# Value projections of tiles 8 to 14 dealt out among the pooling steps of the first attention part

### Which function is being tuned?

```python
def branch_inputs(x, norm_gain, w_in, q_gain, k_gain):
    h = rmsnorm(x, norm_gain)
    z = h @ w_in                    # q | k | v | ag | pu | pg | ma | mp
    ...
    q = rmsnorm(q.reshape(B, N, N_HEADS, HEAD_DIM), q_gain)
    k = rmsnorm(k.reshape(B, N, N_KV_HEADS, HEAD_DIM), k_gain)
    v = v.reshape(B, N, N_KV_HEADS, HEAD_DIM)
    return q, k, v, ag, pu, pg, ma, mp
...
    # attention: a frame in chunk c reads chunks c-2, c-1, c (64 frames each)
    p = jnp.exp(logits - m)
    denom = jnp.sum(p, axis=-1, keepdims=True) + jnp.exp(s - m)
    out = jnp.einsum('...grqk,...kgd->...qgrd', (p / denom).astype(v.dtype), v)
...
    # pooling: trailing means over 2, 4, 8, 16 frames, minus the token
    mixed = (jnp.concatenate(means, axis=-1) - u.astype(jnp.float32)).astype(u.dtype)
    mixed = jnp.einsum('bngc,gcd->bngd', mixed.reshape(B, N, N_POOL_GROUPS, POOL_GROUP), pool_w)
    return mixed.reshape(B, N, POOL_WIDTH) * pool_scale
...
def merge(x, attn_o, ag, pool_o, pg, ma, mp, w_attn_br, w_pool_br, w_out):
    a = (attn_o * jax.nn.silu(ag)) @ w_attn_br
    p = (pool_o * jax.nn.silu(pg)) @ w_pool_br
    return x + (jax.nn.sigmoid(ma) * a + jax.nn.sigmoid(mp) * p) @ w_out
```

### What does the change do?

The values of tiles 8 to 14 are no longer projected in the chunk phases. They are steps of their own in the list of the first attention part, one behind every mix, one behind the first pre and one behind the third pool. The two value weight blocks are loaded into the ring a second time for them. The running count of that part now counts every entry of the list, mix and pre and the values too (32), where it counted pu and pool alone (15). The first PV of tile 8 waits until all seven are in SBUF.

```diff
--- before.py
+++ after.py
@@ -19,6 +19,8 @@
 CH = NTOK // NCH
 EPS = 1e-6
 RING = 8
+
+LATE_VALUES = range(8, 15)
 XS = 8
 
 GORDER = (3, 2, 1, 0)
@@ -108,7 +110,8 @@
                 for t in nxt[n - 2:n - 1]:
                     xb(t)
                 for t in NEW_TILES[c][n - 2:n - 1]:
-                    values(t)
+                    if t not in LATE_VALUES:
+                        values(t)
             for t in nxt[n:n + 1]:
                 step("xa", t)
         if c == 0:
@@ -206,9 +209,23 @@
             step(kind, *a)
         return kind != "th"
 
-    first = list(pool_parts(NG_GATES * NCH, (4 - NG_GATES) * NCH))
+
+    first, late = [], list(LATE_VALUES)
+    for p in pool_parts(NG_GATES * NCH, (4 - NG_GATES) * NCH):
+        first.append(p)
+        n_k = sum(k == p[0] for k, a in first)
+        if p[0] == "mix" or (p[0], n_k) in (("pre", 1), ("pool", 3)):
+            first.append(("v", (late.pop(0),)))
+
+    def first_step(kind, a):
+        if kind == "v":
+            step("v", a[0], 0, banks=[dense_bank()], blocks=[("v", 0, 1), ("v", 1, 1)])
+        else:
+            pool_step(kind, a, dense_bank)
+        return True
+
     later = list(early_parts())
-    n_one, n_two = sum(k in ("pu", "pool") for k, a in first), sum(k != "th" for k, a in later)
+    n_one, n_two = len(first), sum(k != "th" for k, a in later)
     taken = [0]
 
     def fill(upto, parts, do):
@@ -227,7 +244,7 @@
     def fill_at(x):
 
         if x <= 2 * n_first:
-            fill(n_one * x / (2 * n_first), first, lambda k, a: pool_step(k, a, dense_bank))
+            fill(n_one * x / (2 * n_first), first, first_step)
         else:
 
             fill(n_one + (n_two - 4) * (x - 2 * n_first) / (2 * (len(items) - n_first)), later, early_step)
@@ -236,7 +253,7 @@
     scores(items[0], 1)
     for n, item in enumerate(items):
         if n == n_first:
-            fill(n_one + 1, first, lambda k, a: pool_step(k, a, dense_bank))
+            fill(n_one + 1, first, first_step)
             step("early")
             taken[0] = n_one
         if n + 1 < len(items):
@@ -1023,7 +1040,7 @@
                     if u > 1:
                         e.wait_ge(emptied[b], u - 1)
                     for kc in range(8):
-                        wv = ring[:, number[("v", kc // 4, 0)] % RING, (kc % 4) * 256:(kc % 4 + 1) * 256]
+                        wv = ring[:, number[blocks[kc // 4]] % RING, (kc % 4) * 256:(kc % 4 + 1) * 256]
                         ins = e.matmul(pb[b][0:n, 0:256], lhsT=hT[:, kc, t0:t0 + n], rhs=wv, start=(kc == 0), stop=(kc == 7))
                     ins.then_inc(filled[b], 1)
                 elif kind == "gate":
@@ -1054,6 +1071,10 @@
                     t, sq, kb = a
                     q0, nq = item_shape(t, sq)
                     W = 4 * nq
+                    if a == (LATE_VALUES[0], 0, 0):
+
+                        for tv in LATE_VALUES:
+                            e.wait_ge(*gone(("v", tv, 0)))
                     (bo, uo), (bd, ud) = banks
                     if uo > 1:
                         e.wait_ge(emptied[bo], uo - 1)
```

### Where does the old version spend its time?

One profiled execution on the slowest core, in us unless ns is written; L12 is line 12 of the kernel. 1 busy time (PEld: TensorE's weight loads), 2 busy tenths in 40 slices (PEclk: granted clock), 3 DMA queues, 4 the chain that ended last, 5 costly groups with the idle time before them and its releaser, 6 DMA issues.

```text
span 711.5 us, 12251 instructions; the slowest of 8 cores (708.4 to 711.5 us)
## 1 busy us (share of the span) xinstructions
PE 655.2 (92%) x3868; PEld 345.9 (49%) x3868; DVE 296.2 (42%) x466; ACT 336.2 (47%) x596; POOL 172.0 (24%) x233
## 2 busy tenths in 40 slices
PE   3888889999999899987779999999999999999998
PEld 2444555455555455533223444444455555555554
DVE  3466644320014354456777455554632222122243
ACT  4577858953333233357766877776621111111100
POOL 4000011000036866330010132222323222333300
PEclk9999999999999999999987999999999999999999
DMA  9989875222210212130023534434379866654463
GB/s 207 238 226 102 142 141 84 30 31 45 34 28 15 46 30 46 26 50 1 0 31 72 75 59 61 67 61 67 60 157 194 175 159 142 124 109 68 70 186 145
DMA packets 36271, 64.10 MB, mean 90 GB/s; under 512 B 3665, under 2 KB 18193, under 8 KB 36210
## 3 DMA queue, kind: packets, MB, share of 16 engines
q0 software_dynamic: 17552, 31.27, 29.5%
q1 hardware_dynamic: 18656, 32.05, 16.8%
q10 hardware_dynamic: 2, 0.00, 0.0%
HBM read 82.39 MB, written 12.64 MB: 134 GB/s over the span
## 4 chain that ended last, share of the span: by engine, by line
PE 73%; ACT 9%; issue 7%; POOL 4%; DVE 3%; DMA 3%; ACTq 0%; SPq 0%; DVEq 0%; POOLq 0%
PE psum L973 61%; PE psum L1050 2%; ACT arena L737 2%; PE psum L1076 2%; PE psum L1080 2%; PE psum L1027 2%; DMA gp<-x 2%; PE psum L1066 2%; ACT ga L706 1%; POOL arena L641 1%; ACT ga L681 1%; POOL arena L645 1%; POOL arena L649 1%; DMA ring<-wts 1%; ACT arena L768 1%
## 5 line engine op out<-in xcount | busy, mean ns | idle before, releaser
L973 PE MATMUL psum<-hT,ring 128*128 128x416 bf16 x2000 | 375.3, 341 | 4.2 <-DVE hT L818 3.4
L973 PEld LDWEIGHTS psum<-hT,ring 128*128 128x128 bf16 x2000 | 193.4, 98 | 165.8 <-issue 20.0
L592 POOL DMA_DIRECT2D ring<-wts x116 | 63.7, 551 | 292.8 <-PE psum L973 283.6
L796 ACT ACTIVATE arena<-psum 128x416 bf16<-128x416 f32 x48 | 24.7, 517 | 121.9 <-PE psum L973 121.9
L737 ACT ACTIVATE arena<-psum 128x1024 bf16<-128x1024 f32 (+1 forms) x70 | 65.2, 932 | 17.8 <-PE psum L1050 15.1
L941 DVE SCALAR_TENSOR_TENSOR arena<-arena,psum 128x416 f32<-128x416 bf16 x48 | 28.2, 588 | 109.0 <-PE psum L973 109.0
L871 DVE TENSOR_TENSOR arena<-arena 128x1024 bf16<-128x1024 bf16 (+1 forms) x70 | 45.2, 649 | 52.8 <-ACT arena L737 37.6
L973 PE MATMUL psum<-ga,ring 128*128 128x416 bf16 x320 | 62.9, 339 | 0.8 <-DMA ring<-wts 0.8
L973 PE MATMUL psum<-gp,ring 128*128 128x416 bf16 x320 | 62.9, 339 | 0.0
L973 PE MATMUL psum<-qm,ring 128*128 128x416 bf16 x320 | 58.4, 339 | 0.0
L899 DVE TENSOR_TENSOR arena<-arena 128x860 f32<-128x860 f32 (+1 forms) x20 | 21.4, 1072 | 72.5 <-ACT arena L761 65.7
(11 more groups left out here) (84 smaller groups left out, 627.8 us busy)
## 6 DMA issues: line engine op xcount, KB each, us to landing
ring<-wts POOLq DMA_DIRECT2D x116, 256.0 KB, 4.6
gp<-x SPq DMA_DIRECT2D x16, 512.0 KB, 17.1
yT<-arena SPq DMA_DIRECT2D x28, 208.0 KB, 2.3
arena<-xT SPq DMA_DIRECT2D x6, 832.0 KB, 6.1
scr<-ga SPq DMA_DIRECT2D x1, 3072.0 KB, 33.3
arena<-scr SPq DMA_DIRECT2D x4, 512.0 KB, 6.6
pw_sb<-xT SPq DMA_DIRECT2D x6, 208.0 KB, 4.4
xrx<-xT SPq DMA_DIRECT2D x6, 208.0 KB, 6.1
```

What stands on the lines that cost most here:

```text
L592: e.dma_start(out=ring[:, i % RING, :], in_=wts[STORED.index((typ, j))]).then_inc(w_in[i % RING], 16)
L796: e.activation(out=th[:, n_m % 2, w, :], in_=pb[b][:, 0:CH], func=AF.Tanh, scale=0.5).then_inc(emptied[b], 1)
L973: ins = e.matmul(pb[b][:, 0:CH], lhsT=wb[:, kc, :], rhs=src[:, kc, cols(c)], start=(kc == 0), stop=(kc == 7))
```

### What were the times without the change?

| What | Value |
|---|---|
| Time, median of 3 runs | 718.86 us (713.97 to 719.65) |
| Profiled execution, its own time | 713.15 us |
| Its span on core 0 | 711.5 us (the cores: 708.4 to 711.5) |
| PE / PEld / DVE / ACT / POOL busy | 92% / 49% / 42% / 47% / 24% |
| Chain that ended last, by engine | PE 73%, ACT 9%, issue 7%, POOL 4%, DVE 3%, DMA 3% |
| Ring loads | 116 of 256.0 KB, 4.6 us to landing |

### What was expected?

The prediction took the kernel as bound by TensorE (92% busy). It summed -3.2 us (chunk phases), +1.2 (projections in attention) and -1.0 (clock) to -3.0 us, so 715.9 us, range 710.0 to 720.5.

### Faster or slower?

Change in run time: -1.4%.

| | Before | After |
|---|---|---|
| Time, median | 718.86 us (713.97 to 719.65, 3 runs) | 706.68 us (706.22 to 707.61, 4 runs) |
| Ratio, 95% interval | | 0.9861 [0.9836, 0.9887] |
| Same kernels, on a second chip | 715.29 us | 705.24 us, ratio 0.9856 [0.9819, 0.9893] |
| Span of the slowest core in the profile | 711.5 us | 706.0 us |
| Mean span of the 8 cores | 709.8 us | 703.0 us |

The kernel became 1.4% faster, about 10 us; 3 us had been forecast. The ratios, and the median of the kernel before in the first row, leave out executions disturbed by a slower state of the chip. (The profiled execution of before took 713.15 us, at the fast end of its runs, so the two profiles differ by less than the medians do.)

What follows compares the result with a forecast made beforehand.

Steps and rivals of the forecast that it cites:

- The projections cost a net 1.2 us in the attention part: Attention part: 6.1 us of moved projections mostly cover waits for the score exponential; +1.2 us in the sum.
- The new count helps because it leaves fewer items without TensorE work between their score steps: Attention part: six first halves empty with 15 filler steps, only three with 32 entries; no size of its own.
- VectorE might be overloaded by seven more evictions, and this could cost up to 6 us: Attention part: VectorE's queue makes the projections cost their full 6.1 us, giving 724 us; slower by over 1% had chance 0.05.
- 3.2 us are gained in the chunk phases: Chunk phases: five of seven removed projections lie on the chain, 4.4 us; with ScalarE near behind, 3.2 us counted as gained.
- 1.0 us comes back from the clock: Attention part: TensorE's clock falls to 0.67 at 370 to 380 us; with fewer gaps, 1 us counted as gained.

### Why was the prediction wrong?

The direction was right. The size was not: 715.9 us had been forecast with a range from 710.0, and 706.7 us was measured. The main cause of the gain is that in the attention part, from the first score matmul to the first exponential of the merge gates, TensorE got rid of more idle time than it took on in work. At full clock it did 5.9 us more work (54.25 us busy for 48.34) while its idle time fell from 20.7 to 10.8 us, and the part took 64.9 us instead of 68.9. The rest came from seven value projections fewer ahead of the part (2.2 to 2.6 us) and from a clock that no longer fell in it (1.7 us on the mean core).

- **The projections cost a net 1.2 us in the attention part.** This is the step that failed: at full clock the part got 4.0 us shorter. The step was worked out by taking, for each item, the larger of TensorE's fillers and the wait for the score exponential. It took some 5 us of these waits as filled, for 6.1 us of work, and that was about right: the waits put down to the exponential fell by 5.6 us (15.8 to 10.2), for 5.9 us of work. What it put at nothing is TensorE's waits for VectorE. They fell by 4.0 us (4.4 to 0.4), and VectorE stood in the sum as a cost only. (The names tell which engine came last in a wait, not which part of the change removed it; that is in the next point.) Nor did the sum price the new running count by itself, which had to carry much of the gain: with the new count and no projection moved the kernel took 710.2 us (0.9932 of before). Adding the projections in the part then cost next to nothing: with them computed in the chunk phases and again in the attention part the kernel took 711.03 us (0.9941), 0.8 us more, for about 6 us more matmul work (the fillers stand in other halves there too, and the two effects are not parted).
- **The new count helps because it leaves fewer items without TensorE work between their score steps.** Right, and larger than thought, but only one of two reasons. Up to the 21st score matmul every kernel in which only the running count gave TensorE's steps new places took 23.2 us at full clock, and every one with the old places 25.2 us, whatever VectorE's steps did. The second reason had no place in the sum: VectorE's steps of the pooling no longer stand in a block. With every TensorE step left where it was, and mix and pre taken in halves of their own, the stretch from the 21st to the 53rd score matmul took 35.5 us instead of 36.6, and the kernel 0.9965 of before [0.9945, 0.9985]. With TensorE's steps in the new places but mix and pre held back to the next of them, the kernel took 1.0017 of before: up to the 21st score matmul it was the same 2.0 us ahead, and then it lost them behind the 53rd, where TensorE stood for 4.82 us at one place, waiting for the last mix. The order of one engine carries this: in the trace before, the add of pre and the two pool evictions (1.12 and 1.20 us) run ahead of a score multiply, and ScalarE then waits 1.13 us for that multiply. The Trainium skill, "Perfetto Trace Analysis", section "Tensor Engine Instruction (MATMUL, LD_WEIGHTS)", calls the queues of ScalarE and VectorE "strict FIFO", first in, first out; the trace agrees, with the multiply behind the evictions and that 1.13 us.
- **VectorE might be overloaded by seven more evictions, and this could cost up to 6 us.** It did not. Its busy time in the part rose from 52.99 to 53.92 us while its blocks were taken apart. The forecast read its 9.69 us busy in 10 at the end of the part as an engine near its limit; over the part it was busy for 53 of 69 us.
- **3.2 us are gained in the chunk phases.** About right in size: the first score starts 2.2 us earlier in the first pair of profiles, 2.6 us on the second chip. The reading behind it was not right, and that the size came out is in part luck. Five projections were taken to lie on the chain of waits, all but those of tiles 9 and 12; the trace before has six on it, 5.4 us, all but that of tile 10 (tile 9 at 71.75 us, tile 12 at 89.01 us). Four of them, 3.6 us, lay ahead of the last phase, which begins only 1.8 us earlier, as ScalarE then sets the pace. Within the last phase two projections of 0.87 us are gone, but a fall of the clock took most of that back: two query or key projections ran for 2.31 and 2.17 us instead of 1.57 and 1.41. On the two cores without that fall the first score comes at 310.1 us on average, 3.0 us before the 313.1 us of such cores in the kernel before.
- **1.0 us comes back from the clock.** Too low. In the part the clock was at its 1.2 GHz level for 7.7 us on the mean core before and never after. Within the kernel before, the core with none of it took 68.9 us, those with 10.2 us took 70.9 to 71.1, the one with 13.7 us took 72.0. Against the mean of 70.6 us the clock returned 1.7 us.

Together: 4.0 us by fewer waits, 1.7 us by the clock and 2.2 to 2.6 us ahead of the part are 7.9 to 8.3 us. The mean of the 8 cores fell by 8.4 us on the second chip (710.1 to 701.6). The time is that of the slowest core, which fell by 10.3 us, because it stood 3.5 us above the mean before and 1.6 us after. The forecast had no term for this.

### What carries over to other kernels?

When filler work is dealt between the steps of a latency-bound loop, count every engine's share of it and not only that of the engine to be filled: a step without matmuls still stands in VectorE's queue ahead of what the loop waits for. Take a sum by the larger of two engines as a bound only after the third engine's order has been read from the timeline. Work moved from a stretch where it lies on the chain into one with idle time can be free; that is found by putting it in both places and seeing that the second copy costs almost nothing. And compare variants at the same instruction all through the loop: the kernel with new places for TensorE and VectorE's work held together looked like a plain loss (1.0017), though it was 2.0 us ahead early in the loop and lost its lead at one late wait.

### What did the runs show of the hardware?

The granted clock fell without any long stop of TensorE. In the kernel before, the longest wait of PE in the attention part was 1.5 us and PE was busy for about 70% of it, yet on 7 of 8 cores the clock was at 1.2 GHz for 3.4 to 13.7 us. In the changed kernel (54.25 us busy of 65) it stayed full on all 8 cores in two profiled executions; with the values in both places, and the same matmuls in the part, it fell for 3.4 us on five of 8 cores. The same program thus shows different falls on different cores, and a single core's row of the clock says little. What a fall costs depends on what it meets: 3.4 us at half speed cost 1.6 us in the kernel with the values moved and the old count (66.6 against 68.1 to 68.2), and 0.4 and 1.1 us on two cores of the kernel before (69.3 and 70.0 against 68.9), where PE was waiting for other engines through much of it; 13.7 us cost 3.1 us there. Another fall, near 95 us and ahead of the part, was seen on one of 8 cores before and on 14 of 16 after. It is not bound to the change, as it came on four of 8 cores with the new count alone too, but it was more frequent with the values taken out of the chunk phases (20 of 24 cores profiled, against 14 of 40 with them there).
